# Expert weights loaded as 8 KB runs, with tokens and activations taken at the matching stride

## The diff under test

In the gate, up and down loads, partition p now takes neighbouring rows of the matrix: rows 8p to 8p+7 of gate and up, rows 2p and 2p+1 of down. A gate or up load so reads and writes 8 KB in one run per partition, where it was eight runs of 1 KB; a down load 8 KB in one run, where it was two of 4 KB. The contraction tile k then holds features k, k+8, k+16, ..., so the gather takes xres with a step of 8 elements (32 bytes), and the transposes take aS with a step of 2 elements (8 bytes). The number and shapes of all instructions stay.

```diff
             def rfront(j, s):
                 for x in range(2):
                     for half, w in enumerate((wg, wu)):
                         sp.dma_start(w_both(s, x)[:, :, half, :],
-                                     w[bass.ds(2 * j + x, 1)].rearrange("e (k p) c -> p (e k) c", p=P))\
+                                     w[bass.ds(2 * j + x, 1)].rearrange("e (p k) c -> p (e k) c", p=P))\
                             .then_inc(r_front[s], 16)

             def rdown(j, s):
                 for x in range(2):
                     sp.dma_start(w_down_of(s)[:, x],
-                                 wd[bass.ds(2 * j + x, 1)].rearrange("e (f p) n -> p (e f) n", p=P))\
+                                 wd[bass.ds(2 * j + x, 1)].rearrange("e (p f) n -> p (e f) n", p=P))\
                         .then_inc(r_back[s], 16)
...
                             ins = pe.matmul(wb[:, half, (k % 4) * P:(k % 4 + 1) * P],
-                                            xres[:, t, k * P:(k + 1) * P],
+                                            xres[:, t, k:D:KT],
                                             sel_in[:, t].rearrange("p x c -> p (x c)"),
                                             start=t == 0, stop=t == TT - 1)
...
                     for f in range(2):
-                        ins = pe.transpose(wb[:, 3, f * P:(f + 1) * P], aS[:, f * P:(f + 1) * P], ident)
+                        ins = pe.transpose(wb[:, 3, f * P:(f + 1) * P], aS[:, f:HID:2], ident)
                     ins.then_inc(r_turned, 1)
```

## What the kernel has to compute

```python
def _hier_moe(x, w_group, b_group, w_router, b_router, w_gate, w_up, w_down):
    """Top-1 expert group, then top-2 experts inside it; weight = p_group * softmax(top2)."""
    ...
    comb = (g_onehot[:, :, None] * within[:, None, :]).astype(x.dtype)
    out = jnp.zeros_like(xt)
    for grp in range(MOE_GROUPS):
        h = (jax.nn.silu(jnp.einsum("td,edf->tef", xt, w_gate[grp]))
             * jnp.einsum("td,edf->tef", xt, w_up[grp]))
        out = out + jnp.einsum("tef,efd->td", h * comb[:, grp, :, None], w_down[grp])
    return out.reshape(bsz, seq, d)
```

## The kernel as it stood

| | us |
|---|---|
| median of 3 runs (1834.4 to 1837.47) | 1836.24 |
| span of the profiled execution | 1830.8 |
| PE busy in the span | 1674.9 (91%) |
| PEld (weight loads, beside PE) | 1187.3 (65%) |
| DVE busy | 635.8 (35%) |
| ACT busy | 386.3 (21%) |
| expert stage, first gate/up matmul to end of the last L1187 | 1481.29 to 1770.81 |

### Its profile

How to read it: one execution, slowest core, us unless ns; L and a number is a source line. 1 busy time by engine, 2 the same in 40 slices (tenths; PEclk the granted TensorE clock), 3 DMA queues, 4 the chain that set the end, 5 groups by cost and what they waited for, 6 DMA issues and landing times.

```text
span 1830.8 us, 21459 instructions
## 1 busy us (share of the span) xinstructions
PE 1674.9 (91%) x8209; PEld 1187.3 (65%) x8209; DVE 635.8 (35%) x1267; ACT 386.3 (21%) x785; POOL 110.2 (6%) x106
## 2 busy tenths in 40 slices
PE   6997999998969999978998998999989689999978
PEld 3554877766637777757897897898874444444433
DVE  2323222223332222223764754766751211111121
ACT  2223221113222122122222213223211111111110
POOL 1000000000000000002112022022100000000000
PEclk9998999999979999979998999999989789999989
DMA  7444344426323544252202202202201659999970
GB/s 223 114 115 149 115 138 137 158 71 167 87 70 122 174 161 137 92 161 69 70 2 70 70 1 71 70 1 93 93 1 48 228 192 351 341 344 339 341 251 23
DMA packets 213175, 249.80 MB, mean 136 GB/s; under 512 B 17578, under 2 KB 190242, under 8 KB 212978
## 3 DMA queue, kind: packets, MB, share of 16 engines
q1 hardware_dynamic: 211696, 245.92, 42.1%
q0 software_dynamic: 720, 2.61, 0.5%
q10 hardware_dynamic: 690, 0.28, 0.1%
HBM read 247.67 MB, written 1.11 MB: 136 GB/s over the span
## 4 chain that ended last, share of the span: by engine, by line
PE 88%; DVE 5%; ACT 3%; issue 2%; POOL 1%; ACTq 0%; DMA 0%; POOLq 0%; DVEq 0%
PE wb L838 17%; PE acc L855 8%; PE wb L924 6%; PE wb L1160 6%; PE acc L1014 5%; PE wb L738 5%; PE acc L1022 4%; PE acc L1026 4%; PE wb L1146 3%; PE acc L814 3%; PE acc L1187 3%; PE wb L1178 3%; PE wb L929 3%; PE acc L1102 3%; PE acc L1229 2%
## 5 line engine op out<-in xcount | busy, mean ns | idle before, releaser
L838 PE MATMUL wb<-hT,W 128*128 128x256 f32 x1408 | 307.2, 379 | 0.0
L838 PEld LDWEIGHTS wb<-hT,W 128*128 128x128 f32 x1408 | 267.5, 190 | 44.2 <-issue 8.6
L855 PE MATMUL acc<-W,work 128*128 128x512 f32 x352 | 154.8, 593 | 2.1 <-DVE work L1662 2.1
L1799 DVE TENSOR_TENSOR work<-work,acc 128x512 f32<-128x512 f32 x176 | 120.5, 688 | 63.4 <-PE acc L1022 46.5
L1650 DVE SCALAR_TENSOR_TENSOR work<-wb,cols,work 128x255 f32<-128x255 f32 x88 | 42.5, 483 | 268.0 <-ACT work L1324 261.2
L924 PE MATMUL wb<-hT,W 128*128 128x256 f32 x512 | 122.4, 394 | 0.0
L855 PEld LDWEIGHTS acc<-W,work 128*128 128x128 f32 x352 | 66.7, 190 | 78.4 <-issue 77.3
L1014 PE MATMUL acc<-work 128*128 128x128 f32 x768 | 105.9, 287 | 10.5 <-issue 10.5
L1160 PE MATMUL wb<-W,work 128*64 128x512 f32 x512 | 113.4, 595 | 1.0 <-DVE work L1940 1.0
L1014 PEld LDWEIGHTS acc<-work 128*128 128x128 f32 x768 | 97.1, 199 | 16.4 <-issue 11.4
L924 PEld LDWEIGHTS wb<-hT,W 128*128 128x128 f32 x512 | 99.2, 199 | 13.1
(11 more groups left out here) (298 smaller groups left out, 1911.6 us busy)
## 6 DMA issues: line engine op xcount, KB each, us to landing
W<-in_w_up_dram SPq DMA_DIRECT2D x44, 1024.0 KB, 7.9
W<-in_moe_w_gate_dram SPq DMA_DIRECT2D x32, 1024.0 KB, 12.4
W<-in_moe_w_up_dram SPq DMA_DIRECT2D x32, 1024.0 KB, 12.9
W<-in_w_down_dram SPq DMA_DIRECT2D x22, 1024.0 KB, 5.0
W<-in_gdn_w_in_dram SPq DMA_DIRECT2D x16, 1024.0 KB, 9.3
wide<-in_moe_w_down_dram SPq DMA_DIRECT2D x16, 1024.0 KB, 9.6
work<-in_moe_w_down_dram SPq DMA_DIRECT2D x16, 1024.0 KB, 11.6
W<-in_w_qkv_a_dram SPq DMA_DIRECT2D x24, 512.0 KB, 6.5
```

Source lines behind the costliest of these rows:

```text
L838: ins = pe.matmul(wb[:, bank, half * T:(half + 1) * T], w[:, kt, f * P:(f + 1) * P], hT[:, kt, :], start=kt == 0, stop=kt == KT - 1)
L855: ins = pe.matmul(all_acc[2 * t + n], aT[:, s, f, t * P:(t + 1) * P], w_down(s)[:, f, n * 512:(n + 1) * 512], start=False, stop=False, ski ...
L1799: dve.tensor_tensor(x, x, acc[:, bank, :], ALU.subtract).then_inc(ready, 1)
```

## Measured

New time over old: 1.0312, so slower.

The kernel after took 1891.12 us (median of 4 runs, 1888.39 to 1892.75), the kernel before beside it 1835.32 us (1832.72 to 1837.47). The ratio is 1.0312, 95% interval 1.0292 to 1.0332: slower by 55.8 us. The spans of the two profiled executions are 1888.8 and 1830.8 us.

What follows compares the result with a forecast made beforehand. The prediction took TensorE to bound the kernel in the expert stage, where the change acts. It summed 0 us for the loads and 0 us for the gather to 1836 us, range 1831 to 1893 us.

Steps and rivals of the forecast that it cites:

- the expert stage is bound by TensorE: Expert stage: 15 periods of 18.22 us in which the chain of waits holds only matmuls; no expert load ends a wait.
- the 8 KB runs bring nothing: Gate, up and down loads in the expert stage: faster loads leave the chain as it is, 0 us.
- the gather has no room for a slower weight load: Gather: 32 loads per pair, one per 112 ns on the path, against an estimated 114 ns per 128-column load.
- the term of 0 us in the sum: Gather's weight loads of xres: the 32-byte step costs nothing, as a load already takes 0.9 ns a column; 0 us.
- The strongest way to the other side: Gather: each stepped weight load takes twice its 112 ns, adding 57 us and giving 1893 us; chance of slower 0.36.
- the transposes of the inner activations do not matter: Expert stage: the two transposes of aS, read with a step of 8 bytes, are 0.22 us of a period.

## Afterwards

### Why the prediction was wrong: the step doubles the time of a load that nothing hides

The main cause of the 55.8 us is the step of 32 bytes with which the gather (L1146, where TensorE picks the tokens of each pair of experts) loads xres as its stationary operand. The gather's two pieces on the chain of waits went from 1.98 and 1.79 us a pair to 4.01 and 3.79 us. With that step alone, the loads of weights from HBM left as they were, the kernel took 1895.79 us against 1833.13 us. With the new HBM loads alone it took 1832.99 us.

- **That the expert stage is bound by TensorE, and that the 8 KB runs bring nothing: right.** With the new HBM loads alone the ratio is 0.9993 (interval 0.9976 to 1.001), though the transfers became cheaper: the DMA share fell from 1.07 at 349 GB/s to 0.95 at 361 GB/s. Before the change no expert load was the end of a wait of TensorE; the 15 periods from the first to the last gate/up product were 18.22 us each on average, all of it matmuls. A busy share of 1.07 of the DMA engines looked like a limit and was none for TensorE in these 16 pairs.
- **That the gather has no room for a slower weight load: right.** In the gather each load of 128 columns stands against a matmul of 128 columns, one per 112 ns. The load with the step takes 237 ns and sets the pace. With 32 loads for each of 16 pairs that is 32 x 16 x (237 - 112 ns) = 64 us; the traces show 63.9 us in the first gather and the 15 periods. Outside of these the profiled execution after the change is 5.9 us shorter; 3.7 us of that are two products that the change does not touch and that ran at a higher granted clock (0.70 in place of 0.50, and 1.00 in place of 0.80).
- **That the step of 32 bytes costs the gather's load nothing, the term of 0 us in the sum: wrong, and this decided the forecast of 1836 us.** The argument was that a load already takes its columns at 0.9 ns each, the pace of a moving operand, and so would keep it with the step. But an equal pace of two reads without a gap says nothing of a read with one. The pace holds, or nearly, with a step of 4 or 8 bytes (112 and 118 ns for 128 columns) and halves with one of 16 or 32 bytes (233 and 237 ns, 1.85 ns a column). The moving operand keeps it no better: with a step of 32 bytes on the gate/up weights that product took 14.83 us a pair in place of 7.02, 1.81 ns a column. The Trainium skill, "SBUF — State Buffer", section "Door 1: The DMA port swizzle", says that SBUF has lines of 16 bytes and that a line needs at least two hits for full bandwidth; the four steps agree with it: with two elements of float32 in 16 bytes the load takes 118 ns against 112, with one about twice as long. The same note puts the free stride at 4 elements of float32; here a step of 4 elements took 233 ns, and the measurement decides. That the line is the mechanism is the page's word; the runs show between which two steps the loss begins, and no step other than 1, 2, 4 and 8 elements was run.
- **The strongest way to the other side, each stepped load at twice its 112 ns: it is what happened, and its time came close partly by luck.** It was priced at 57 us and 1893 us. The gather lost 64 us in the trace, as the load takes 2.1 times as long, and a shorter time outside the gather hid part of that: 1891.12 us was measured, inside the range of 1831 to 1893 us by 2 us only. The stepped gather alone cost 62.7 us. The chance given to slower, 0.36, was too low for a rival that no row spoke against: nothing in the trace before had a stationary or moving operand with a step, so the forecast of no cost rested on an argument alone.
- **That the transposes of the inner activations do not matter: right.** Their step is 8 bytes, and they stay at 0.23 us of a pair (0.22 before). The notes on the profile before say that a float32 transpose appears as two instructions; in the expert stage the trace shows one each (x2 for the two transposes of a pair), and two for each matmul of float32. No number hung on it.
- **A rival that came up only after the result, that the 8 KB runs arrive faster and their writes slow TensorE's reads: fallen.** With the new HBM loads alone the gather pieces are 1.98 and 1.79 us, as before.

### What to carry to other kernels

A layout that makes a transfer's runs longer moves its step to whoever reads the tile: if the transfer ended no wait, the change has nothing to win. In float32, keep at least two neighbouring reads within 16 bytes on the free axis of a matmul's operands. For the stationary operand a step of 2 elements cost 0.2 us of a pair of 18.22 us, and one of 4 or 8 elements doubled the time of the load; for the moving operand only a step of 8 elements was run, and it doubled the read. A stepped stationary operand did no harm where its load still fitted beside the matmul: 64 columns at a step of 32 bytes beside matmuls at 219 ns cost 0.06 us a pair; 128 columns beside matmuls at 112 ns cost 4 us a pair.

### What the hardware showed that I had not expected

- In the gather's weight loads the read of a float32 column goes from 0.92 to 1.82 ns between a step of 8 bytes and one of 16, and hardly further to 32 bytes (112, 118, 233 and 237 ns for 128 columns at steps of 4, 8, 16 and 32 bytes).
- The moving operand pays the same, 0.86 to 1.81 ns a column at 32 bytes, in matmuls that by their pace run two side by side.
- The record of a load can grow without any change to it: the transposes' load went from 142 to 202 ns when only the gather ahead of it became slower, at no cost on the path.
